# Retention scores of a step's first two tiles moved behind its first two projections, and output projection waits split by quarters of rows

### Which function is being tuned?

```python
def odd_mixer(h, pos, s_ret, w_in, ret_norm_w, w_out):
    q, k, v, g = split_cols(h @ w_in, ODD_SPLITS)          # 4 heads, keys of 256, values of 512
    q = rotary(to_heads(q), pos)
    k = rotary(to_heads(k), pos) * (DK_C ** -0.5)
    o, s_new = chunked_decay_attention(q, k, to_heads(v), ld, s_ret)
    return gated_head_norm(o, to_heads(g), ret_norm_w, h.dtype) @ w_out, s_new

# within chunked_decay_attention, per chunk, with carried state s:
scores = einsum('bhtd,bhsd->bhts', qc, kc) * dec
o      = einsum('bhts,bhse->bhte', scores, vc) + einsum('bhtd,bhde->bhte', qc * exp(b), s)
s_new  = exp(b_last) * s + einsum('bhsd,bhse->bhde', kc * exp(b_last - b), vc)
```

### Which lines change?

In `odd_attn` the second tile's scores (`oa`) get a step of their own right behind the first tile's, so that both stand behind the first two projections and the first tile's `ob` comes one projection later. The third tile's scores stay where they were; the number of steps is the same. In the output projection the wait stands in the loop over rows: before each quarter (four matmuls of 128 rows) it waits for that head (odd layer) or that mixer (even layer) alone.

```diff
@@ odd_attn
         steps[0].append(("oa", g, h, tiles[0]))
+        steps.append([("oa", g, h, tiles[1])])
         for n, t in enumerate(tiles):
             steps.append([("ob", g, h, t)] + ([("oq", g, h, t), ("oy", g, h, t)] if t < SAMPLE else []))
-            if n + 1 < len(tiles):
+            if 1 < n + 1 < len(tiles):
                 steps.append([("oa", g, h, tiles[n + 1])])
@@ tensor_program, "op"
-                if l == 0:
-                    for t in BLOCKS[g][b]:
-                        E.wait_ge(ogt, ("ec", g, 1, t))
-                else:
-                    E.wait_ge(ogr, ("od", g, 3, b))
-                    if g == 2 and b == 1:
-                        E.wait_ge(ogr, ("sf", g, 3, 1))
-                        E.wait_ge(d_hs, 1)
                 py = take(P.bank[u, "F"], ycp, u)
                 for kc in range(nkc):
+
+                    if l == 0 and kc % 4 == 0:
+                        for t in BLOCKS[g][b]:
+                            E.wait_ge(ogt, ("ec", g, kc // 4, t))
+                    elif l and kc % 4 == 0:
+                        E.wait_ge(ogr, ("od", g, kc // 4, b))
+                        if g == 2 and b == 1:
+                            E.wait_ge(*((d_hs, kc // 4) if kc < 8 else (ogr, ("sf", g, kc // 4, 1))))
                     ins = mm(py[:, 0:n], w[:, kc // 8 if l else m % 2, kc % 8, :], HB[b][:, kc, 0:n], start=kc == 0, stop=kc == nkc - 1)
```

### What did one profiled run look like?

The page is one execution under the profiler, slowest core; times in us unless marked ns, Lnnn a source line. Parts: engine busy times, 40 slices in busy tenths (PEclk is TensorE's granted clock), DMA queues, the critical chain, the costliest instruction groups (busy, mean ns, idle before and its releaser), DMA issues.

```text
span 3680.4 us, 60606 instructions; the slowest of 8 cores (3653.1 to 3680.4 us)
## 1 busy us (share of the span) xinstructions
PE 3242.4 (88%) x21014; PEld 1967.6 (53%) x21014; DVE 1459.0 (40%) x3124; ACT 1465.4 (40%) x2716; POOL 544.9 (15%) x799
## 2 busy tenths in 40 slices
PE   7976789999989999778999888899986799988898
PEld 3643456565556555344656545465654566745554
DVE  2166532315632313654141665413165413266422
ACT  3254532325542414463232555323165523355522
POOL 1113310001210010231001012100112210012200
PEclk9987899999999999889999999999988999999999
DMA  9737575553567674767556465757768866567660
GB/s 163 117 67 147 94 131 97 90 83 69 101 113 132 162 118 91 166 137 123 92 94 93 113 155 118 134 96 172 115 134 185 146 112 113 84 166 181 109 109 35
DMA packets 209380, 437.66 MB, mean 119 GB/s; under 512 B 26285, under 2 KB 78013, under 8 KB 209088
## 3 DMA queue, kind: packets, MB, share of 16 engines
q0 software_dynamic: 107728, 308.79, 52.2%
q1 hardware_dynamic: 101360, 125.01, 10.7%
HBM read 683.64 MB, written 58.85 MB: 202 GB/s over the span
## 4 chain that ended last, share of the span: by engine, by line
PE 66%; DVE 13%; ACT 7%; DMA 7%; issue 6%; POOL 1%; DVEq 0%; ACTq 0%; SPq 0%; POOLq 0%
PE PS L712 17%; PE PS L703 15%; PE PS L699 15%; PE PS L740 6%; PE PS L728 4%; PE PS L758 3%; DVE TMP L1177 2%; DMA WSR<-wgu 2%; DVE X L1137 2%; PE PS L690 2%; DMA WDR<-sret 2%; DMA ret_s<-WDR 2%; DVE XN L1172 2%; DVE YB L1134 1%; PE PS L851 1%
## 5 line engine op out<-in xcount | busy, mean ns | idle before, releaser
L699 PE MATMUL PS<-XN,WSR 128*128 128x384 bf16 (+1 forms) x4224 | 763.0, 322 | 62.3 <-DMA WSR<-wgu 27.3
L1134 DVE TENSOR_TENSOR HB<-SGR,PS 128x384 bf16<-128x384 f32 (+1 forms) x528 | 280.3, 531 | 1330.6 <-PE PS L703 1175.8
L703 PE MATMUL PS<-XN,WSR 128*128 128x384 bf16 (+1 forms) x4224 | 753.1, 322 | 7.5 <-DVE HB L1134 7.5
L712 PE MATMUL PS<-HB,WDR 128*128 128x384 bf16 (+1 forms) x4224 | 667.5, 317 | 0.0
L699 PEld LDWEIGHTS PS<-XN,WSR 128*128 128x128 bf16 x4224 | 415.7, 99 | 331.3 <-issue 105.7
L942 ACT ACTIVATE SGR<-PS 128x384 f32<-128x384 f32 (+1 forms) x528 | 248.3, 471 | 814.7 <-PE PS L699 794.7
L703 PEld LDWEIGHTS PS<-XN,WSR 128*128 128x128 bf16 x4224 | 418.5, 99 | 254.6 <-issue 25.7
L712 PEld LDWEIGHTS PS<-HB,WDR 128*128 128x128 bf16 x4224 | 413.2, 98 | 234.1
L740 PE MATMUL PS<-XN,WSR 128*128 128x384 bf16 (+2 forms) x2544 | 469.8, 337 | 13.7 <-ACT HB L1093 4.8
L1426 POOL DMA_DIRECT2D WSR<-wgu x264 | 140.7, 534 | 1428.0 <-PE PS L703 1242.2
L740 PEld LDWEIGHTS PS<-XN,WSR 128*128 128x128 bf16 (+1 forms) x2544 | 253.1, 103 | 166.9 <-issue 49.4
(11 more groups left out here) (175 smaller groups left out, 2990.9 us busy)
## 6 DMA issues: line engine op xcount, KB each, us to landing
WSR<-wgu POOLq DMA_DIRECT2D x264, 512.0 KB, 6.0
WDR<-wd POOLq DMA_DIRECT2D x96, 704.0 KB, 15.0
WSR<-ewin POOLq DMA_DIRECT2D x84, 512.0 KB, 7.8
WSR<-owin POOLq DMA_DIRECT2D x72, 512.0 KB, 6.4
WDR<-sret SPq DMA_DIRECT2D x64, 512.0 KB, 5.6
ret_s<-WDR SPq DMA_DIRECT2D x64, 512.0 KB, 5.9
WSR<-owout POOLq DMA_DIRECT2D x24, 512.0 KB, 8.0
yT<-YB SPq DMA_DIRECT2D x5, 1536.0 KB, 6.9
```

The lines of the kernel that those rows point to most:

```text
L699: ins = mm(pg[:, 0:n], w[:, 0, kc, :], XN[b][:, kc, 0:n], start=kc == 0, stop=kc == 7)
L703: ins = mm(pu[:, 0:n], w[:, 1, kc, :], XN[b][:, kc, 0:n], start=kc == 0, stop=kc == 7)
L712: ins = mm(py[:, 0:n], WD[m][:, j, :], HB[b][:, j, 0:n], start=j == 0, stop=j == 21)
L1134: return tt(out=out, in0=a, in1=b2, op=ALU.mult)
```

### How fast was the old version?

| | before |
|---|---|
| time, median of 3 runs | 3765.91 us (3685.24 to 3886.76) |
| profiled execution, its time | 3681.89 us |
| span of the slowest core in the profile | 3680.4 us (cores 3653.1 to 3680.4) |
| busy in the span: PE, DVE, ACT, POOL | 88%, 40%, 40%, 15% |
| chain that ended last: PE, DVE, ACT, DMA, issue | 66%, 13%, 7%, 7%, 6% |

### What was predicted before the run?

TensorE was taken to bound the kernel, also in the retention projections. Gains of 6 us (output projection) and 17 us (scores), less 11 us given back, made 12 us off 3765.91, about 3754 us; range 3668 to 3800 us.

### Faster or slower?

The edit saved 0.88% of the run time.

| | before | after |
|---|---|---|
| time, median (runs) | 3729.39 us (6) | 3658.62 us (6) |
| ratio, after to before | | 0.9912, 95% interval 0.9883 to 0.9942 |
| profiled execution, its time | 3681.89 us | 3654.25 us |
| spans of the eight cores | 3653.1 to 3680.4 us | 3626.5 to 3652.7 us |
| PE busy in the slowest core | 3242.4 us | 3227.8 us |

The 3765.91 us that the forecast started from, and the medians before, contain executions in which the cores of one die ran at a lower clock; undisturbed ones before took 3685 to 3693 us, so this document goes by the ratio: 0.88% of about 3690 us is 32 us, with an interval of 21 to 43 us.

What follows compares the result with a forecast made beforehand.

Steps and rivals of the forecast that it cites:

- The direction and both places: Whole kernel: net 12 us less, from waits in the output projection and around the odd layer's scores.
- the change adds and removes no work, so only TensorE's waits can move: Whole kernel: TensorE bounds it and its work stays the same, so only its waits change; net 12 us less.
- The term for the output projection: Output projection: twelve of a unit's sixteen matmuls run ahead of the wait; about 2 us in each of three groups, 6 us.
- The term for the scores: Odd layer's retention, second tile's scores moved ahead: 17 us gained on three waits, 11 us given back.
- 17 us off three waits: Odd layer: 6 of 9.4 us (tile's second step), 7 of 14.7 (state unit), 4 of 15.4 (scores awaiting sample state's sums).
- 11 us back: Odd layer: first tile's state update and copy now stand behind the rotation; 24 blocks lose 0.45 us each.
- The waits through which it expected the loss: Odd layer: second tile reads the state copy two projections later, not three; sum of squares has one projection fewer; 11 us.
- The level: Whole kernel's starting time: 12 us taken off 3765.91 us, giving about 3754 us.

### Why was the prediction wrong?

It forecast 12 us less, and 3754 us, from 3765.91; measured was a ratio of 0.9912 (0.9883 to 0.9942), about 32 us less, and 3658.62 us, below the range (3668 to 3800 us). A change within 2%, the outcome with the chance 0.93, is what came.

**The direction and both places were right.** The change pays in the odd layer's projections (612.4 to 598.4 us over three groups) and in the output projections (282.9 to 272.5 us, both layers); all other stages together changed by 1.9 us.

**The main cause of the gain is both parts, in about equal shares.** With the split waits of the output projection alone the kernel took 0.9957 of the time before (about 16 us less), with the second tile's scores moved alone 0.9963 (about 14 us less, interval 1 to 27); their sum, 0.80%, is within the interval of the whole change's 0.88%.

**The step that failed: "the change adds and removes no work, so only TensorE's waits can move".** The work stayed the same, but its time did not: the forecast priced a wait at its idle time alone. After a long wait TensorE also ran slower: in the output projection of group 0 it sat idle for 6.84 us, the granted clock went to 0.5, and the next sixteen matmuls took 5.28 us; with the idle time filled by matmuls that nobody reads they took 2.76 us. That fill left every wait as it was and added 129 matmuls in all, and the kernel still became faster (0.9971, interval 0.9960 to 0.9982). In the profiles the change took 17.6 us of idle time away and 8.7 us of busy time, 26.3 us in all; the busy time fell mainly because 18.0 us less of it pass at 1.2 GHz. In that proportion (26.3 to 17.6) the forecast's 12 us of idle time would have come to 18 us; the rest lies in the sizes below.

**The term for the output projection, 6 us, was too small.** It took 2 us in each of three groups, in the odd layer alone, and only the idle time. TensorE's waits for the last gated heads fell from 17.3 to 8.3 us in the odd layer (mean over the cores): two long ones got 2 us shorter each, and three short ones (2.3, 1.1 and 1.5 us) went. In the even layer, which the sum had left out, the output projection's idle time fell by 1.4 us. With the clock, the split waits alone shortened the output projections by 10.8 us (7.1 in the odd layer, 3.7 in the even one) and the stage ahead of the odd ones by 2.6.

**The term for the scores, 17 us less 11, was right in the net by luck: both halves were wrong.** The forecast counted 17 us off three waits, and 11 us back because the tile's state update and its copy now stand behind the rotation. The three waits fell by 30.2 us, mean over the cores: a tile's second step (which makes its new state) for the scores' product 10.4 to 1.8 us, the state units (which update the sample's states in between) for the same product 14.9 to 2.6, the scores for the state units' sums 15.7 to 6.4. The waits through which it expected the loss hardly grew: the one for the copy of the state went from 0.8 to 0.9 us, the one for the squares from 2.9 to 3.4. What was given back came mainly through a wait that it had not named. The new state now stands behind the rotation, directly behind a state unit whose update on VectorE also waits for the rotation, and it wants the PSUM bank that this update reads: 14.7 to 31.5 us. The tile's own update did come late, as the forecast said, but it is the state units that wait for it, 4.5 us. With the rotation put one place later the 31.5 us only went to the next state unit (30.5 us), and the time stayed (0.9914).

With the scores moved alone, idle time in this stage fell by 6.7 us (6 forecast) and the stage by 10.0; the rest is busy time, with 5.6 us less at 1.2 GHz. With the whole change the stage fell by 14.0 us: 7.3 are idle time, 3.7 the shorter wait at the stage's end for the first output projection, and 3.0 busy time.

**The level was off as well.** The forecast took its 12 us off the median of 3765.91 us; the lowest time before, 3685.24 us, was the level to start from. From there 12 us less is 3673 us, and the lower end of the range, 3668 us, left room for 17 us, not for 32. The size of the change comes from ratios and does not depend on this.

### What carries over to other kernels?

Price a long TensorE wait (here 5 to 7 us) at its idle time plus the slower matmuls behind it: look at the granted clock of the stretch after the wait, and, where the wait can't be shortened, see whether other matmuls can stand in it. When a unit is moved ahead of a long instruction on an in-order engine, list what has come behind that instruction in its place, and which PSUM bank each of those holds; here the state unit's update stood behind the rotation all along, and what had moved in behind it was the matmul that wants its bank. Waiting per quarter of the reduction, at the matmul that needs it, cost nothing measurable here and took about 2 us out of a 6.84 us wait.

### What was not expected of the hardware?

Useless matmuls in an idle stretch made the kernel faster: 129 of them, 23.4 us of TensorE's busy time, for 11 us less in all (interval 7 to 15 us). The granted clock behind a 6.8 us idle stretch was 0.50, and 1.00 with the stretch filled. In the kernel after, the same unit's twelve early matmuls left 4.78 us of idle time behind them, and the clock fell there too (granted 0.50 behind it); the last four took 1.44 us. The second row gives the stretch, its length, PE busy, PEclk, DMA share and GB/s:

```profile
1048.27 1.44 PE L729 MATMUL PS<-HB,WSR 128*128 128x384 bf16 x4 [4.78 <-POOL HB L1492]
...
1048.27:1051.20 2.93, 2.93 (x12) 0.50 0.00 0
```
